# Weighted expert rows put by indirect store in a scratch and summed token-major at the end, down product one pair later

## The diff under test

Each assignment of a token to an expert gets a row number of its own in a scratch in HBM: row 2 + 2t or 3 + 2t for the two experts of token t, rows from 530 on for empty places. The combine products, the adds into `Y`, the memset of `Y` and the six transposes at the end are gone. ACT multiplies the down result by the token's weight as it copies it to `outs`, and GpSimd stores `outs` (128 rows of 4 KB) by indirect DMA. After the last pair the two rows of each token are read back, added, multiplied by the gate row and added to the residual, token-major: prompt tokens on VectorE, sample tokens on GpSimd. The residual is transposed to token rows before the expert stage (`xr`), and the gate rows go through a scratch (`shr` 2 and 3). The down product of a pair comes after the next pair's gate and up products, and the weight loads follow this order. The transposed rows go to banks 5 and 6.

```diff
-        tokw = rows3(348, 1 + NE)
+        tokw = rows3(504, 1 + 2 * NE)
...
-        Y = attT
-        yout = yq[:, 0:3 * D].rearrange("p (a d) -> p a d", a=3)
+        xtok = [attT[:].rearrange("p c t -> p (c t)")[:, D * a:D * a + D] for a in range(2)] + \
+            [rs[:].rearrange("p c t -> p (c t)")[0:NS, 0:D]]
+        grow = rs[:].rearrange("p c t -> p (c t)")[0:NC, 0:D]
+        row_to = sb("expert_rows", [128, NE // 2], I32)
...
-        jobs += [("sw",), ("shr", 0), ("shr", 1), ("yn",)]
+        jobs += [("sw",), ("shr", 0), ("shr", 1), ("shr", 2), ("shr", 3), ("yn",)]
...
-        jobs += [("lg", 7)] + [("hx", a, 1) for a in range(3)] + [("rk",)]
-        late = [("yt", a, f) for f in range(2) for a in range(3)]
+        jobs += [("lg", 7)] + [("hx", a, 1) for a in range(3)] + [("xr", a, f) for a in range(2) for f in range(2)]
+        jobs += [("rk",), ("xr", 2, 0), ("xr", 2, 1)]
...
+        got = [mslot[0][:, 0:2 * D].rearrange("p (w d) -> p w d", w=2),
+               mslot[0][:, 2 * D:4 * D].rearrange("p (w d) -> p w d", w=2),
+               mslot[1][0:NS, 0:2 * D].rearrange("p (w d) -> p w d", w=2)]
+        gate_p, gate_s = mslot[1][:, 2 * D:3 * D], mslot[1][0:NS, 3 * D:4 * D]
...
+        turns = []
+        for j in range(NPAIR):
+            turns += [(j, 0), (j, 1)] + ([(j - 1, 2)] if j else [])
+        turns += [(NPAIR - 1, 2)]
+
         def load_no(j, kind, e):
-            return 6 * j + 2 * kind + e
+            return 2 * turns.index((j, kind)) + e
...
+            sp.wait_ge(gate_done, rounds * NPAIR)
+            sp.dma_start(gate_p, ga_d[NS:NC, :].to_broadcast([128, D])).then_inc(gate_in, 16)
+            sp.dma_start(gate_s, ga_d[0:NS, :]).then_inc(gate_in, 16)
+
+            sp.wait_ge(eo_st, rounds * (16 * NPAIR))
+            for a, (t0, n) in enumerate(TOK):
+                rows = eo_d[2 + 2 * t0:2 + 2 * (t0 + n), :].rearrange("(t w) d -> t w d", w=2)
+                sp.dma_start(got[a][0:n], rows).then_inc(got_in[a], 16)
+
+            yp_d = t["y_prompt"].rearrange("o q d -> (o q) d")
+            for a in range(2):
+                sp.wait_ge(y_rows, a + 1)
+                sp.dma_start(yp_d[128 * a:128 * a + 128, :], got[a][:, 0, :]).then_inc(o_y, 16)
+            sp.wait_ge(ysum, 3)
+            sp.dma_start(t["y_sample"].rearrange("b o d -> (b o) d"), got[2][:, 0, :]).then_inc(o_y, 16)
+            sp.wait_ge(o_y, 16 * 3)
...
+                def fetch(j):
+
                     pool.wait_ge(idx_ready, r * NPAIR + (j + 1))
-                    if j:
-                        pool.wait_ge(b7_filled, r * NFILL + (fill_no["xf", j - 1, 1] + 2))
-                    else:
-                        pool.wait_ge(b7_filled, r * NFILL + 1)
+                    pool.wait_ge(xf_filled, (r * NPAIR + j) * 2 + 1)
                     pool.sem_inc(rows_may_move, 1)
                     pool.indirect_dma_start(xrow, None, h2_d, bass.IndirectOffsetOnAxis(idx[:, j:j + 1], 0))\
                         .then_inc(xr_full, 16)
+
+                def give(j):
+
+                    pool.wait_ge(out_ready, (r * NPAIR + j) * 2 + 3)
+                    pool.sem_inc(rows_may_move, 1)
+                    pool.indirect_dma_start(eo_d, bass.IndirectOffsetOnAxis(row_to[:, j:j + 1], 0), outs, None)\
+                        .then_inc(eo_st, 16)
+                    pool.wait_ge(eo_st, (r * NPAIR + (j + 1)) * 16)
+                    pool.sem_inc(outs_free, 1)
+
+                fetch(0)
+                fetch(1)
+                for j in range(NPAIR):
+                    if j + 2 < NPAIR:
+                        fetch(j + 2)
+                    if j:
+                        give(j - 1)
+                give(NPAIR - 1)
+
+            pool.wait_ge(got_in[2], 16)
+            pool.wait_ge(gate_in, 32)
+            ys = got[2]
+            link(g.tensor_tensor(ys[:, 0, :], ys[:, 0, :], ys[:, 1, :], ALU.add), ysum)
+            link(g.tensor_tensor(ys[:, 0, :], ys[:, 0, :], gate_s, ALU.mult), ysum)
+            link(g.tensor_tensor(ys[:, 0, :], ys[:, 0, :], xtok[2], ALU.add), ysum)
...
+            def put_out(r, j):
+
+                it = r * NPAIR + j
+                act.wait_ge(outs_free, it + 1)
+                for q in range(2):
+                    act.wait_ge(down_done, it * 2 + (q + 1))
+                    fn(outs[:, 512 * q:512 * q + 512], banks[2 + q][:], ACT.Copy, scale=wsl[:, j:j + 1]).then_inc(out_ready, 1)
...
                 fn(gact, banks[0][:], ACT.Silu).then_inc(silu_ready, 1)
                 if j + 1 < NPAIR:
-                    gathered(r, j + 1, 0)
+                    for h in range(2):
+                        gathered(it + 1, h)
+                if j:
+                    put_out(r, j - 1)
                 act.wait_ge(actT_done, it + 1)
                 fn(aT.rearrange("p k s -> p (k s)"), banks[4][:], ACT.Copy).then_inc(actT_ready, 1)
...
+                v.tensor_scalar(idx[:, j:j + 1], sbank[:, 0:1], 1.0, -1.0, ALU.max, ALU.add).then_inc(idx_ready, 1)
+
+                dve.wait_ge(to_step, (r * NPAIR + j) * 2 + 1)
+                v.tensor_scalar(to_f, sbank[:, 0:1], 0.5, spare, ALU.is_lt, ALU.mult).then_inc(to_step, 1)
+                dve.wait_ge(to_step, (r * NPAIR + j) * 2 + 2)
+                v.scalar_tensor_tensor(to_f, sbank[:, 0:1], 2.0, to_f, ALU.mult, ALU.add).then_inc(to_step, 1)
+                dve.wait_ge(to_step, (r * NPAIR + j) * 2 + 3)
+                for e in range(2):
+                    p, c = slice(64 * e, 64 * e + 64), 1 + 2 * j + e
+                    v.tensor_copy(wsl[p, j:j + 1], sbank[p, c:c + 1])
+                    ins = v.tensor_tensor(row_to[p, j:j + 1], to_f[p], sbank[p, NE + c:NE + c + 1], ALU.add)
+                ins.then_inc(b7_read, 1)
...
-            def combined(it):
-                dve.wait_ge(comb_read, it * 8 + 1)
-                for c in range(KD):
-                    dve.wait_ge(comb_filled, it * 8 + (c + 1))
-                    v.tensor_tensor(Y[:, c, :], Y[:, c, :], banks[5 + c % 2][:, 0:T], ALU.add).then_inc(comb_read, 1)
...
-                    it = r * NPAIR + j
-                    multiply(it)
-                    v.tensor_scalar(selT[:, j % 2, :], tokrow, idf[:, j:j + 1], wsl[:, j:j + 1],
-                                    ALU.is_equal, ALU.mult).then_inc(selT_ready, 1)
-                    if j:
-                        combined(r * NPAIR + (j - 1))
+                    multiply(r * NPAIR + j)
...
+            dve.wait_ge(gate_in, 32)
+            for a in range(2):
+                dve.wait_ge(got_in[a], 16)
+                y = got[a]
+                link(v.tensor_tensor(y[:, 0, :], y[:, 0, :], y[:, 1, :], ALU.add))
+                link(v.tensor_tensor(y[:, 0, :], y[:, 0, :], gate_p, ALU.mult))
+                v.tensor_tensor(y[:, 0, :], y[:, 0, :], xtok[a], ALU.add).then_inc(y_rows, 1)
...
-            def combine(r, j):
-
-                it = r * NPAIR + j
-                pe.wait_ge(selT_ready, it + 1)
-                for c in range(KD):
-                    if c % 4 == 0:
-                        pe.wait_ge(out_ready, it * 2 + (c // 4 + 1))
-                    pe.wait_ge(comb_read, it * 8 + max(c, 1))
-                    mm(banks[5 + c % 2][:, 0:T], outs[:, 128 * c:128 * c + 128], selT[:, j % 2, :], start=True, stop=True)\
-                        .then_inc(comb_filled, 1)
-
             pe.wait_ge(tokrow_ready, 1)
-            pe.wait_ge(tokw_ready, 1)
+            pe.wait_ge(tokw_ready, 2)
             rounds = pe.value_load(rounds_sb[0:1, 0:1], min_val=1, max_val=5)
             with pe.Fori(0, rounds) as r:
+                it0 = r * NPAIR
                 ids(r, 0)
-                turn(r, 0, 0)
-                turn(r, 0, 1)
+                turn(it0, 0)
+                turn(it0, 1)
                 ids(r, 1)
                 for j in range(NPAIR):
                     gate_up(r, j)
-                    if j:
-                        combine(r, j - 1)
+                    if j + 1 < NPAIR:
+                        turn(it0 + (j + 1), 0)
+                        turn(it0 + (j + 1), 1)
                     if j + 2 < NPAIR:
                         ids(r, j + 2)
-                    if j + 1 < NPAIR:
-                        turn(r, j + 1, 0)
-                    turn_act(r * NPAIR + j)
-                    if j + 1 < NPAIR:
-                        turn(r, j + 1, 1)
-                    down(r, j)
-                combine(r, NPAIR - 1)
-            for j in late:
-                a, f, (t0, n) = j[1], j[2], TOK[j[1]]
-                pe.wait_ge(yfin, 4 * f + 5)
-                ps = start(j)
-                for q in range(4):
-                    ins = flip(ps[0:n, 128 * q:128 * q + 128], xT[:, 4 * f + q, t0:t0 + n])
-                done(ins, j)
+                    if j:
+                        down(r, j - 1)
+                    turn_act(it0 + j)
+                down(r, NPAIR - 1)
```

(123 more changed lines are left out.)

55 lines of the change are left out of this document (13 added, 42 removed).

## What the kernel has to compute

```python
h2 = rms_norm(x, w['g_norm2']) * (1 + sc2) + sh2
# grouped_moe(h2): comb[t, e] is the weight of the token's two experts, 0 for the others
act = jax.nn.silu(jnp.einsum('td,edf->tef', t, w_gate)) * jnp.einsum('td,edf->tef', t, w_up)
act = act * comb.astype(act.dtype)[..., None]
y = jnp.einsum('tef,efd->td', act, w_down)      # D = 1024, F = 512, 16 experts
x = x + gt2 * y
```

## Where the time went without the edit

| | before |
|---|---|
| timed, median (range) | 1012.93 us (1009.65 to 1025.04) |
| the profiled execution's own time | 1022.93 us |
| its span | 1021.3 us |
| mean granted TensorE clock | 0.901 |
| PE busy | 870.7 us (85%) |
| DVE busy | 379.1 us (37%) |
| ACT busy | 295.5 us (29%) |
| POOL busy | 130.7 us (13%) |
| DMA, mean over the span | 217 GB/s |
| DMA in the slices 31 to 37 of 0 to 39 (25.5 us each, 791 to 970 us) | 426 to 431 GB/s |
| DMA in slices 38 and 39 | 345 and 43 GB/s |

### Profiler output for the unedited kernel

How to read it: one execution, slowest core, us unless ns; L and a number is a source line. 1 busy time by engine, 2 the same in 40 slices (tenths; PEclk the granted TensorE clock), 3 DMA queues, 4 the chain that set the end, 5 groups by cost and what they waited for, 6 DMA issues and landing times. The chain is left out here.

```text
span 1021.3 us, 12455 instructions
## 1 busy us (share of the span) xinstructions
PE 870.7 (85%) x4471; PEld 602.3 (59%) x4471; DVE 379.1 (37%) x940; ACT 295.5 (29%) x625; POOL 130.7 (13%) x155
## 2 busy tenths in 40 slices
PE   3587997889899878999889993799927999999996
PEld 3356775666666655787788882688823344444343
DVE  3054434443443440443749837211160022221113
ACT  1022123343442441475638542000211111111012
POOL 5300000000000001104215545000030000000000
PEclk9689897987878797999879997799967999999998
DMA  7993332371726245131268998946353999999981
GB/s 216 323 236 109 99 125 62 104 227 62 244 77 204 73 140 168 56 122 42 87 231 253 275 297 265 389 166 215 115 207 111 429 429 429 426 431 429 427 345 43
DMA packets 131367, 221.88 MB, mean 217 GB/s; under 512 B 24472, under 2 KB 117088, under 8 KB 125140
## 3 DMA queue, kind: packets, MB, share of 16 engines
q1 hardware_dynamic: 119666, 191.18, 53.2%
q0 software_dynamic: 7552, 25.30, 7.5%
q10 hardware_dynamic: 4090, 4.62, 1.4%
HBM read 207.99 MB, written 13.10 MB: 216 GB/s over the span
## 5 line engine op out<-in xcount | busy, mean ns | idle before, releaser
L1500 PE MATMUL bank<-h_normed,weight_ring 128*128 128x264 f32 x1152 | 289.7, 412 | 0.0
L1500 PEld LDWEIGHTS bank<-h_normed,weight_ring 128*128 128x128 f32 x1152 | 233.2, 205 | 49.9 <-issue 5.2
L1760 PE MATMUL bank<-arena,h_normed 128*64 128x512 f32 x192 | 85.8, 604 | 0.0
L1379 DVE TENSOR_TENSOR arena<-arena,bank 128x512 f32<-128x512 f32 x8 | 8.3, 1041 | 171.1 <-PE bank L1760 171.1
L1703 PE MATMUL bank<-y_T,weight_ring 128*128 128x264 f32 x256 | 59.9, 399 | 3.8 <-DVE y_T L1300 3.8
L1703 PEld LDWEIGHTS bank<-y_T,weight_ring 128*128 128x128 f32 x256 | 50.4, 197 | 13.0 <-issue 3.9
L1760 PE MATMUL bank<-weight_ring,h_normed 128*64 128x512 f32 x192 | 56.0, 592 | 0.0
L924 ACT ACTIVATE arena<-arena,expanded 128x128 f32<-128x128 f32 x128 | 38.3, 387 | 32.6 <-DMA arena<-bc_scratch 24.5
L1268 DVE SCALAR_TENSOR_TENSOR arena<-arena,expanded 128x128 f32<-128x128 f32 x128 | 39.3, 384 | 19.5 <-DMA arena<-in_state_ssm 19.4
L1441 PE MATMUL bank<-identity,arena 128*128 128x128 f32 (+5 forms) x236 | 32.3, 280 | 16.4 <-ACT arena L784 10.6
L725 POOL TENSOR_TENSOR arena<-arena 128x512 f32<-128x512 f32 x32 | 40.6, 1299 | 41.7 <-DVE y_T L1040 29.6
(11 more groups left out here) (338 smaller groups left out, 1286.5 us busy)
## 6 DMA issues: line engine op xcount, KB each, us to landing
weight_ring<-in_w_in SPq DMA_DIRECT2D x32, 1024.0 KB, 5.3
weight_ring<-in_w_mod SPq DMA_DIRECT2D x24, 1024.0 KB, 9.3
arena<-in_w_gate SPq DMA_DIRECT2D x6, 2048.0 KB, 17.8
arena<-in_w_up SPq DMA_DIRECT2D x6, 2048.0 KB, 20.8
weight_ring<-in_w_down SPq DMA_DIRECT2D x6, 2048.0 KB, 20.6
weight_ring<-in_w_gate SPq DMA_DIRECT2D x6, 2048.0 KB, 15.8
arena<-in_w_down SPq DMA_DIRECT2D x6, 2048.0 KB, 24.0
weight_ring<-in_w_up SPq DMA_DIRECT2D x6, 2048.0 KB, 19.9
```

Of the source, the lines that this page charges most:

```text
L1500: ins = mm(ps[:, 0:T], w, hT[:, c, :], start=c == 0, stop=c == KD - 1)
L1760: ins = mm(banks[i][BLK * e:BLK * e + BLK, :], xg[:, c, BLK * e:BLK * e + BLK], ws[e][:, c, :], start=c == 0, stop=c == KD - 1, tile_posit ...
```

## Timing with the edit

Change in run time: +2.0%.

The changed kernel took 1034.27 us (median of 4, 1032.98 to 1036.2), the kernel before 1014.52 us beside it (median of 4, 1009.65 to 1025.04): ratio 1.0199, 95% interval 1.0136 to 1.0262. A second measurement gave 1.0115 (1.0065 to 1.0166). The ratios are estimated from fast runs alone, those within 1.5% of a kernel's fastest, so they can differ from the ratio of the medians. The two profiled executions differ by less: spans of 1031.4 and 1021.3 us, 10.1 us.

What follows compares the result with a forecast made beforehand. The weight stream was taken to bound the expert stage once combine was gone; stores, last product and a 22 to 24 us tail ended at 1027 to 1029, so 6 to 8 us on 1012.9 gave 1020 us, range 1007 to 1032.

Steps and rivals of the forecast that it cites:

- the base: Whole kernel: the added 6 to 8 us were put on 1012.9 us, giving 1020 us.
- the size of the added time itself: Expert stage and tail together: the change was to add 6 to 8 us.
- The weight stream takes over as the limit: Expert loop: TensorE would need about 23 us a pair, weights and gather 30.5, so most savings become waiting for weights.
- The stores cost the stream their bytes: Expert stage: six row stores of 0.52 MB join the weight stream, 3.1 MB at 429 GB/s, 7.3 us.
- The last weights at 998 and the last down product's end at 1005: End of expert stage: weights land at 998 us, then a 7.1 us product ends at 1005, against 1005.7 before.
- The tail: After the last down product: copy, indirect store, read back, three GpSimd operations and output take 22 to 24 us, against 15.6.
- The clock: Expert loop: weight waits lower TensorE's granted clock, products outlast the stream, end at 1060 us; chance of slower 0.13.

## Review

### Why the prediction was wrong

The forecast was 6 to 8 us more, 1020 us, in the range of 1007 to 1032. Measured were 1034.27 us against 1014.52, ratio 1.0199 (1.0136 to 1.0262); the second measurement gave 1033.69 against 1020.4, ratio 1.0115 (1.0065 to 1.0166).

The main cause of the slowdown: once the combine products were gone, the stream of expert weights set the pace and no longer TensorE. So the 43 us of combine work (eight times 5.4) bought the changed kernel almost nothing, and what was put in its place is paid in full: row stores and gate rows in the stream, and a read back and a sum behind the last product. From the first gate product to the end the kernel before took 244.7 us and the changed one 256.7, 12 us more. The last down product ends 229.2 us after that first product before and 231.0 us after; the tail behind it is 15.6 us before and 25.65 after. Before, TensorE waited for no weights; after, it waited 32.9 us for them, and its gate and up products, at a lower granted clock, kept it busy for 125.9 us instead of 113.3.

Two steps missed: the base that the added time was put on, and the size of the added time itself, 6 to 8 us where the traces show 12. The steps one by one:

- The weight stream takes over as the limit. This step held. TensorE's period fell to 23.2 us, and then waits of 32.9 us for weights appeared where there had been none. The kernel before with the combine alone taken out got only 13.4 us quicker, 7.5 of it in the tail. With half of each down matrix left unloaded the changed kernel got 31.5 us quicker, and the period of 23.2 us held for longer. One reading in it was off: 28.04 us was taken for the period before, but that is the gap ahead of the last pair alone; the five gaps ahead of it were 29.4 us. So TensorE was only 1.1 us a pair quicker than the 30.5 us of the stream, not 2.5. The comparison comes out the same way.
- The stores cost the stream their bytes: 7.3 us for six of them. This held. With only the last store kept, the last weights landed 7.5 us earlier, counted from the first gate product. The Trainium skill, "DMA: Bandwidth & Descriptors", section "Issuing engines are not separate DMA queues", says that transfers run on the same 16 DMA engines and interleave whichever engine issued them. The traces agree: in windows of 29 us under the stream the total is 427 to 430 GB/s before and 418 to 432 after, with the stores in it.
- The last weights at 998 and the last down product's end at 1005. They came at 998.51 and 1005.75, but that is partly luck. The front of the profiled execution of the changed kernel was 1.8 us shorter. Counted from the first gate product, the weights were forecast for 221.4 us and landed at 223.8, and the product for 228.4 and ended at 231.0. Of the missing 2.4 us, about 1 is a term that the sum left out: 0.56 MB of gate rows are read back at 975.3 us, ahead of the end of the stream. About as much is the start value: before, the stream was put down to end at 990.7, and it was still moving 147 GB/s from 991 to 992.
- The tail. 22 to 24 us were forecast and 25.65 measured. The indirect store with its issue took 4.1 us where the sum had 6; the read back 8.5 where it had 7; GpSimd's three operations 10.0 where it had 7.8. The last is the most mis-sized term: VectorE and GpSimd held each other up. With the sample rows moved to VectorE each of its operations took 1.2 us in place of 3.2, and the tail was 23.1 us. In the second trace of the changed kernel VectorE's second tile, slowed in the same way, ended last, and the tail was 26.7 us. The Trainium skill, "SBUF — State Buffer", section "SBUF: two separate sides", has the two engines share a port pair that one instruction holds to its end, for VectorE operations of two SBUF inputs too when GpSimd reads SBUF. The trace agrees: VectorE's 3.24 us is about its own 1.22 plus 2.0 of waiting while a GpSimd operation ran out.
- The base. This step made the largest miss: "So 6 to 8 us are added to 1012.9". The sum was worked out on an execution of 1022.93 us and its result added to a median of 1012.93, though the profiled execution stood 10 us above it. That execution had a slow front, 15.1 us slower up to the first gate product than another trace of the same kernel, which has nothing to do with the experts. Ten runs of the changed kernel included one with a quick front (1021.95); the others lie between 1030 and 1036. So of the 19.8 us between the first two medians about 12 are the change, and the rest fits the front's spread. 1022.9 + 7 would have been 1030, and what is then missing are the 4 to 6 us of the two steps above. A range that holds only one kind of front was too narrow: before, its times covered 1009.65 to 1025.04 already.
- The clock. The way to a much slower time was said to be a lower granted clock through the waits. It did fall, to 0.88 and 0.91 in windows of the loop where before it was 1.00, and single gate and up products from the ring buffers took up to 1112 ns where before the longest took 593. In the traced chain of the changed kernel it cost nothing: every product between two loads there took 7.10 us. With only the last store kept it cost 1.7 us, as the last down product began at 0.50. The end at 1060 us did not come.

That the changed kernel takes a slow front more often than the kernel before is possible and wasn't shown: the front's code has a few more transposes, a wider table of token weights and a store of the gate rows, and a kernel with the same front, the one with the sample rows on VectorE, had two quick runs in four. How the new place of the down product does by itself wasn't tried alone either. With the combine taken out of the kernel before and the old order kept, a pair takes TensorE 24.3 us while the filled buffers last, and 23.2 in the new order; but two traces without combine and without seven or all of the stores, one in the old and one in the new order, need 223.2 and 225.2 us from the first gate product to the end of the last down product. So the 1 us a pair went into waiting too, and the new order brings no sizeable gain.

### What to carry to other kernels

Before taking work off an engine, work out the period of the transfer stream under it: here 13.1 MB a pair at 429 GB/s is 30.5 us against TensorE's 29.4, so that taking off 5.4 us a pair could bring no more in the products than the 7 us by which the last weights were early (it brought 5.9), and adding a store in its place costs its bytes. Take a period from the middle of the loop, as the last pair can lack work that the others have. Work that sat inside the loop and moves behind it, as the read back and the sum did here, is paid in full at the tail. When a trace and the timed median are 10 us apart, take the difference between kernels from stretches that start at the same event, and give the range the spread of the base.

### What the runs showed of the hardware

- A VectorE operation on two 128x1024 float32 SBUF tiles took 1.22 us alone and 3.24 us beside a GpSimd operation of 8x1024. The partition counts are that different, so it isn't the amount of data: the two took turns.
- An indirect store of 128 rows of 4 KB landed 3.4 us after its issue when nothing else ran, and a gather of the same size after 4.6 to 4.8 us; both took about 11 us under the full stream.
- Stores to HBM and loads from it shared one rate: with the 3.2 MB of six stores gone the same loads ended 7.5 us sooner, counted from the first gate product, at a total that stayed at about 429 GB/s.
- The same program, on the same inputs, had a granted clock of 0.84 in one execution and of 0.91 in another between 180 and 240 us, and differed by 15.1 us at the expert stage.
